# Differential attention in pairs of steps, and other orders of work in dt, output projection and convolution

## Chip, cores and metric

One core of one Trainium2 chip runs the whole program. The metric is the device time of one execution in microseconds.

## The reference, cut to what matters

A hidden state x of 512 tokens by 1024 features goes through two layers of a first kind and two of a second, all in float32.

```python
# first kind, per layer
h = rmsnorm(x, attn_norm_g); proj = h @ w_in
gm_u, gm_v, ssm_z, ssm_xbc, ssm_dt, q, k, v, gates = split_cols(proj, IN_SIZES)
y_a = spatial_gating(gelu(gm_u), gelu(gm_v))      # 512 wide
y_b = mamba2_mixer(ssm_z, ssm_xbc, ssm_dt)        # 1024 wide, 16 heads; xbc passes a convolution of 4 taps
y_c = diff_attention(q, k, v)                     # 4 heads
merged = g0 * (y_a @ w_a) + g1 * (y_b @ w_b) + g2 * (y_c @ w_c)    # g: sigmoid(gates)
x = x + merged @ w_out
x = x + ffn(rmsnorm(x, ffn_norm_g))               # 1024 -> 2 x 2816 -> 1024

# differential attention, per head and 128 queries, two score maps of 64 features
p = softmax(where(k_pos <= q_pos, q @ k.T / 8, -inf))
w = p[0] - lam * p[1]
out = rmsnorm(w @ v, subln_g) * (1 - lam_init)    # eps 1e-6 in the mean of squares

# second kind, per layer
y_mla = latent_attention(...) * silu(g_mla)       # 8 heads of 96
y_conv = B * conv3(C * c_h) * silu(g_conv)        # B, C, c_h: projections of 512
y_swa = window_attention(...) * silu(g_swa)       # 8 heads, window 128
x = x + concat(y_mla, y_conv, y_swa) @ w_out
```

## The kernel before

**Weight products.** Every dense product runs over *slabs*: a slab is a piece of weights of 8 tiles of 128 input features by 128 output features, which gives one 128 x 512 result. For float32 accuracy each operand is split in a high and a low part, and each of the 8 tiles takes three matmuls (`mm3`, L574 to L576: high by high, low by high, high by low), so 24 matmuls of 512 columns per slab. For that, SyncE's queue loads the slab into `w_raw` (four buffers, waits for a free one), ScalarE writes the high part (`split_hi`, L564), VectorE subtracts it for the low part (`split_lo`, L569), three slabs ahead of TensorE. `hi_ahead(s)` and `lo_ahead(s)` put the two halves of the split of slab s + 3 into the streams of ScalarE and VectorE. Activations are split likewise: the high tiles on ScalarE or VectorE, the low ones on VectorE or GpSimd (L558). Results go to four PSUM banks `pg` in turn (*units*), everything else that TensorE does to four banks `pm`, whose order `PM.take` fixes ahead of time (L346 to L356).

**Order.** The instruction stream of each engine is written out by hand, and the engines meet at semaphores only. An engine works its stream strictly in order. So the place of an instruction in its stream is what decides who waits.

**Differential attention.** It runs among 19 slabs (`FILLS1`), called fills, numbered n from 0. There are 16 steps (4 heads by 4 blocks of 128 queries); step n has 1 to 4 blocks of keys. After fill n TensorE computes the two score maps of step n (L2274) and then the transposes of the weights of step n - 2 (`LAG` 2, L655). VectorE, at step n: for each map mask, maximum, negation (L1578 to L1580), then its part of merging branch b (L1587 to L1597), then, after both exponentials, reciprocals, scaling and combination of the two maps to `w_ready` (L1604 to L1608), last the low half of a weight split. ScalarE, at step n: first the high half of a weight split, which waits for its transfer, then copies of V's product, gates, the copies of the transposed weights of step n - 2 (L1046), then the two exponentials (L1055). The product with V of head h (L2229) stands in the middle of fill 4(h + 1) + 2. At the end the sums of squares of the heads' outputs go over ScalarE to a square root with eps as bias, and VectorE takes the reciprocal.

**dt.** At the start of a layer of the first kind, a small product over the 8 tiles of h gives dt (L2088 to L2097). Before each tile TensorE waits until both its high and low part are there; ScalarE writes the high parts (`norm_act`), VectorE and GpSimd the low ones; VectorE's stream has a weight split ahead of the last two tiles in layer 0 (L1375). The convolution's slabs (xbc) follow dt.

**Output projection.** The first of its slabs waits tile by tile for high and low part of the merged branches (L2295). The last low tile comes from VectorE (L1635), the others from GpSimd.

**Second kind of layer.** Latent attention runs among fills too, two steps each (`maximum`, L1814, then `weights`). The first 12 fills are slabs of the short convolution and its gates, in threes: C, B, c_h. In VectorE's stream, after the attention of fill g: in fills 2, 5, 8, 11 `conv_tile(i, 0)` (C times c_h, first tap), in fills 3, 6, 9, 12 `conv_tile(i, 1)` (two taps) and `conv_tile(i, 2)`, with the product with B (L1802), which frees that unit's bank, the product with the gate (L1807), and `y_high`, a cast to the high part (L1832) that lets GpSimd subtract the low part. The normalization of window attention (`swa_norm`) stands in some of the later fills.

## Time and profile before

| | |
|---|---|
| median of 3 runs | 2549.91 us (2548.46 to 2550.89) |
| profiled execution | 2549.62 us, its span 2547.9 us |
| TensorE busy, matmuls | 2528.0 us (99%), 12345 matmuls |
| VectorE busy | 1600.4 us (63%) |
| ScalarE busy | 1172.1 us (46%) |
| GpSimd busy | 322.3 us (13%) |
| DMA | 221.93 MB, mean 87 GB/s |
| granted TensorE clock | full speed: mean 1.0 |

The span is the time from the first to the last record of the profiled execution. Its own time is a little longer. A matmul's duration in the rows is longer than the distance of its start from the next one's, as matmuls are pipelined and their ends are modelled: distances of starts give the pace. In rows of the timeline, brackets hold the idle time of the engine before the instruction and what ended it. The names of tiles are those of the memory that they share, so `arena`, `conv_in`, `rinv` and `sq` also stand for tiles laid over them: the exponentials are in `arena` or `sq`, the transposed weights in `conv_in` or `rinv`, and `rinv` holds most small statistics.

### The profile page before, as it was taken

The page shows a single profiled execution, that of the slowest core. Times are in us where ns is not written, and L with a number is a line of the kernel's source. Part 1 is how long each engine was busy: PE and PEld are TensorE (multiplying, and loading weights), DVE is VectorE, ACT ScalarE, POOL GpSimd, SP SyncE. Part 2 cuts the span into 40 slices and gives each one's busy share as a digit, 9 for nine tenths or more (in the row PEclk, how much of TensorE's full clock was granted, in tenths as well). Part 3 has the DMA queues.
Part 4 walks back from the last instruction along what each step waited for, and adds up shares of the span by engine and source line. Part 5 has one row for each costly group of instructions (what it writes and reads, how often), then busy time and mean ns, then how long its engine had stood idle before and what let it go on. Part 6 is the DMA issues. An engine that isn't in the chain of part 4 may idle for free.

```text
span 2547.9 us, 34401 instructions
## 1 busy us (share of the span) xinstructions
PE 2528.0 (99%) x12345; PEld 2057.2 (81%) x12345; DVE 1600.4 (63%) x2484; ACT 1172.1 (46%) x2124; POOL 322.3 (13%) x256
## 2 busy tenths in 40 slices
PE   8999999999999999999999999999999999999999
PEld 7887887788888887887877888888888777887777
DVE  6745767566777336638667557775345677647765
ACT  6434544434333235436353443333246555575463
POOL 1024200010111001225010201110010001210010
PEclk9999999999999999999999999999999999999999
DMA  6443342333333455442443333333324222332322
GB/s 130 104 83 67 86 89 75 63 103 91 99 97 91 103 104 89 92 79 71 91 84 63 85 92 95 95 99 94 101 81 106 83 66 61 87 95 75 83 61 73
DMA packets 417918, 221.93 MB, mean 87 GB/s; under 512 B 52704, under 2 KB 400896, under 8 KB 417536
## 3 DMA queue, kind: packets, MB, share of 16 engines
q1 hardware_dynamic: 417792, 220.26, 35.7%
q8 instruction: 78, 1.28, 0.2%
q14 instruction: 48, 0.39, 0.0%
HBM read 218.12 MB, written 2.10 MB: 86 GB/s over the span
## 4 chain that ended last, share of the span: by engine, by line
PE 94%; DVE 2%; DMA 1%; ACT 1%; issue 1%; SPq 0%; POOL 0%; ACTq 0%; DVEq 0%
PE pg L574 28%; PE pg L576 27%; PE pg L575 27%; PE pm L655 3%; PE pm L2393 1%; PE pm L2274 1%; DMA w_raw<-in_w_in_dram 1%; PE pm L2367 1%; PE pm L2229 1%; DVE w_lo L569 1%; PE pm L2177 1%; PE pm L2407 1%; PE pm L2434 1%; ACT w_hi L564 0%; PE pm L2180 0%
## 5 line engine op out<-in xcount | busy, mean ns | idle before, releaser
L569 DVE TENSOR_TENSOR w_lo<-w_raw,w_hi 128x1024 fp32r<-128x1024 f32 (+3 forms) x440 | 535.5, 1219 | 476.5 <-ACT w_hi L564 474.8
L574 PE MATMUL pg<-h_hi,w_hi 128*128 128x512 f32 x1856 | 737.7, 397 | 1.1 <-DVE conv_in L1802 0.8
L576 PE MATMUL pg<-h_hi,w_lo 128*128 128x512 f32 x1856 | 723.5, 390 | 0.0
L575 PE MATMUL pg<-h_lo,w_hi 128*128 128x512 f32 x1856 | 723.1, 390 | 0.0
L564 ACT ACTIVATE w_hi<-w_raw 128x1024 fp32r<-128x1024 f32 (+3 forms) x440 | 434.6, 988 | 620.5 <-DMA w_raw<-in_w_in_dram 273.5
L574 PEld LDWEIGHTS pg<-h_hi,w_hi 128*128 128x128 f32 x1856 | 348.9, 188 | 74.8 <-issue 5.9
L576 PEld LDWEIGHTS pg<-h_hi,w_lo 128*128 128x128 f32 x1856 | 348.4, 188 | 73.9
L575 PEld LDWEIGHTS pg<-h_lo,w_hi 128*128 128x128 f32 x1856 | 349.0, 188 | 69.0 <-issue 1.0
L574 PE MATMUL pg<-w_hi,h_hi 128*128 128x512 f32 (+2 forms) x448 | 167.4, 374 | 1.5 <-DVE w_lo L569 1.5
L575 PE MATMUL pg<-w_lo,h_hi 128*128 128x512 f32 (+2 forms) x448 | 165.1, 369 | 0.0
L576 PE MATMUL pg<-w_hi,h_lo 128*128 128x512 f32 (+2 forms) x448 | 165.0, 368 | 0.0
L1667 DVE SCALAR_TENSOR_TENSOR arena<-conv_in,par,arena 128x512 f32<-128x512 f32 x176 | 131.8, 749 | 15.2 <-DVE arena L1667 10.6
L574 PE MATMUL pg<-f_hi,w_hi 128*128 128x512 f32 x352 | 136.9, 389 | 0.0
L575 PE MATMUL pg<-f_lo,w_hi 128*128 128x512 f32 x352 | 136.9, 389 | 0.0
L576 PE MATMUL pg<-f_hi,w_lo 128*128 128x512 f32 x352 | 136.9, 389 | 0.0
L1103 ACT ACTIVATE arena<-conv_in,par 128x512 f32<-128x512 f32 x88 | 71.9, 817 | 124.8 <-DVE conv_in L1661 124.8
L558 POOL TENSOR_TENSOR f_lo<-arena,f_hi x44 | 56.9, 1292 | 519.1 <-DVE f_hi L1675 519.1
L1661 DVE TENSOR_TENSOR conv_in<-pg,rinv 128x512 f32<-128x512 f32 x88 | 60.8, 691 | 88.7 <-PE pg L576 79.5
L574 PE MATMUL pg<-nb_parts,w_hi 128*128 128x512 f32 x256 | 101.8, 398 | 0.0
L576 PE MATMUL pg<-nb_parts,w_lo 128*128 128x512 f32 x256 | 99.8, 390 | 0.0
L574 PEld LDWEIGHTS pg<-w_hi,h_hi 128*128 128x128 f32 x448 | 84.3, 188 | 14.8 <-issue 2.8
L576 PEld LDWEIGHTS pg<-w_hi,h_lo 128*128 128x128 f32 x448 | 84.3, 188 | 12.9
(405 smaller groups left out, 3762.7 us busy)
## 6 DMA issues: line engine op xcount, KB each, us to landing
w_raw<-in_w_in_dram SPq DMA_DIRECT2D x184, 512.0 KB, 5.0
w_raw<-in_ffn_w_up_dram SPq DMA_DIRECT2D x88, 512.0 KB, 3.7
w_raw<-in_w_out_dram SPq DMA_DIRECT2D x32, 512.0 KB, 3.8
w_raw<-in_ffn_w_down_dram SPq DMA_DIRECT2D x32, 512.0 KB, 3.8
w_raw<-in_w_branch_b_dram SPq DMA_DIRECT2D x16, 512.0 KB, 3.7
w_raw<-in_ffn_w_down_dram SPq DMA_DIRECT2D x16, 384.0 KB, 3.3
w_raw<-in_w_branch_a_dram SPq DMA_DIRECT2D x16, 256.0 KB, 2.8
w_raw<-in_w_branch_c_dram SPq DMA_DIRECT2D x16, 256.0 KB, 2.8
```

The lines of the kernel that those rows point to most:

```text
L558: return nc.gpsimd.tensor_tensor(lo, value, hi.bitcast(F32), ALU.subtract)
L564: nc.scalar.activation(w_hi[:, s % HI, 0:n], w_raw[:, s % RAW, 0:n], ACT.Copy).then_inc(hi_done, 1)
L569: nc.vector.tensor_tensor(w_lo[:, s % RAW, 0:n], w_raw[:, s % RAW, 0:n], w_hi[:, s % HI, 0:n].bitcast(F32), ALU.subtract)\
L574: nc.tensor.matmul(dst, l_hi, r_hi, start=start, stop=False)
L575: nc.tensor.matmul(dst, l_hi, r_lo, start=False, stop=False)
L576: return nc.tensor.matmul(dst, l_lo, r_hi, start=False, stop=stop)
L655: done = nc.tensor.transpose(dst, src, ident[0:src.shape[0], 0:src.shape[0]])
L1103: nc.scalar.activation(facc[:, j, :], conv_in[:, j, 4:4 + SEQ], ACT.Identity, bias=fconv_b[:, bass.ds(i, 1)], scale=fconv_w[:, i, 2:3]).th ...
L1661: nc.vector.tensor_tensor(conv_in[:, j, 4:4 + SEQ], unit_filled(dve, SL["up"] + j, UN["up"] + j, 4, it), inv[:, :], ALU.mult)\
L1667: nc.vector.scalar_tensor_tensor(facc[:, j, :], conv_in[:, j, 4 - a:4 - a + SEQ], fconv_w[:, i, 2 - a:3 - a], facc[:, j, :], ALU.mult, ALU ...
L2177: done = nc.tensor.matmul(bank[rows, c * P:(c + 1) * P], xdt[:, c, h * 64:h * 64 + 64], seg[:, h % 4, c, :], start=True, stop=c == 0)
L2229: done = nc.tensor.matmul(bank[:, kt * P:SEQ], qkv[:, kt, 1024 + h * P:1024 + (h + 1) * P], wt(h, kt), start=kt == 0, stop=kt == TT - 1)
```

## The change

Five things, all with the same results.

1. **Attention in pairs.** After an even fill n = 0, 2, ..., 14 TensorE computes the scores of steps n and n + 1; the transposes of steps n - 2 and n - 1 stand in the middle of fills 2, 4, ..., 16, after four of the eight tiles and behind the product with V where there is one. VectorE and ScalarE work pairs of steps at these fills; the merge of branch b stays one tile per fill. On ScalarE the copies of the transposed weights come first in a fill and the weight split last.
2. **Combination and sums.** Instead of scaling the first exponential by its inverse sum, VectorE scales the second by lam times the ratio of the two sums (one operation of up to 512 columns less per step). The output thereby stays multiplied by the first sum, which the normalization after it cancels; eps is multiplied by the square of this sum (`sub_eps`). The sums of squares go from PSUM over VectorE (`sums_left`), and one square root for all heads follows on ScalarE.
3. **dt.** TensorE computes the high-part products of tiles 0 to 6 first, then the low ones of all tiles, last the high one of tile 7. In layer 0, VectorE's weight split stands between the values and the low parts of the last two tiles (`between`), and ScalarE writes the last high tiles ahead of its weight split.
4. **Output projection.** In its first slab, of the last two tiles the two matmuls with the high activation come first, and the ones with the low activation last (`late`).
5. **Convolution.** `conv_tile(i, 1)` (the two taps) stays in fill 3 i + 3. The product with B moves to fill 3 i + 1 as `conv_gate`, as a product with the gate. The last product and the cast move from fill 3 i + 3 to 3 i + 4.

The diff, cut to its core:

```diff
--- before.py
+++ after.py
@@ -294,7 +294,9 @@
+        sub_eps = rinv[:, 160:176]
...
+        sum_first = sst.rearrange("p (n e) -> p n e", e=8)[:, :, 4]
@@ -343,15 +345,18 @@
+        SCORES_AT, W_AT = range(0, STEPS, 2), range(2, STEPS + 1, 2)
         for n in range(FILLS1):
...
+            if n in W_AT:
+                PM.take(("w_t", n - 2), 1)
+                PM.take(("w_t", n - 1), 1)
...
-            if n < STEPS:
+            if n in SCORES_AT:
...
-            if LAG <= n < STEPS + LAG:
-                PM.take(("w_t", n - LAG), 1)
+                PM.take(("score", n + 1), 2)
@@ -580,7 +585,7 @@
-        def slab_t(pe, s, u, m, it, a_hi, a_lo, kk, first=True, last=True, mu=None, ready=None, order=None):
+        def slab_t(pe, s, u, m, it, a_hi, a_lo, kk, first=True, last=True, mu=None, ready=None, order=None, late=(), ready_hi=None):
@@ -588,9 +593,17 @@
             for k in order:
+                if k in late:
+                    ready_hi(k)
+                    nc.tensor.matmul(bank, hi[:, k, :], a_hi(k), start=False, stop=False)
+                    nc.tensor.matmul(bank, lo[:, k, :], a_hi(k), start=False, stop=False)
+                    continue
...
+            for k in late:
+                ready(k)
+                done = nc.tensor.matmul(bank, hi[:, k, :], a_lo(k), start=False, stop=last and k == late[-1])
@@ -749,12 +762,14 @@
-        def norm_dve(dve, k, use, s, first, n):
+        def norm_dve(dve, k, use, s, first, n, between=None):
...
             for i in range(first, first + n):
...
+            if between is not None:
+                between()
             for i in range(first, first + n):
@@ -876,8 +891,8 @@
                     if tt == 2:
+                        norm_act(act, 6, 2)
...
-                        norm_act(act, 6, 2)
@@ -1014,7 +1029,6 @@
                 for n in range(FILLS1):
-                    hi_ahead(FILL0() + n)
@@ -1022,10 +1036,14 @@
-                    if n == SUMS_AT:
-                        u = PM["sub_first"]
-                        nc.scalar.activation(sub_sum[:, 0:DA_H - 1, :].rearrange("p h t -> p (h t)"), sums_of(pm_filled(act, u), TT * (DA_H - 1)), ACT.Copy)\
-                            .then_inc(pm_free[u % 4], 1)
+                    for k in (n - 2, n - 1) if n in W_AT else ():
+                        h, qi, u = k // TT, k % TT, PM[("w_t", k)]
+                        if h >= 2:
+                            act.wait_ge(pm_ready, PM[("pv", h - 2)] + 1)
+                        bank = pm_filled(act, u)
+                        for kt in range(qi + 1):
+                            done = nc.scalar.activation(wt(h, kt)[:, (qi - kt) * P:(qi - kt + 1) * P], bank[:, kt * P:(kt + 1) * P], ACT.Copy)
+                        done.then_inc(pm_free[u % 4], 1)
@@ -1036,36 +1054,26 @@
-                    if LAG <= n < STEPS + LAG:
...
-                    if n < STEPS:
-                        qi = n % TT
-                        if n >= 3:
-                            act.wait_ge(pm_ready, PM[("w_t", n - 3)] + 1)
+                    for k in (n, n + 1) if n in SCORES_AT else ():
+                        qi = k % TT
+                        if k >= 3:
+                            act.wait_ge(pm_ready, PM[("w_t", k - 3)] + 1)
...
-                            u, o = PM[("score", n)] + m, 8 * n + 2 * m
-                            act.wait_ge(S("neg_max"), past("neg_max") + 2 * n + m + 1)
-                            nc.scalar.activation(ee[n % 3][:, m, 0:(qi + 1) * P], pmb(u)[:, 0:(qi + 1) * P], ACT.Exp,
+                            u, o = PM[("score", k)] + m, 8 * k + 2 * m
+                            act.wait_ge(S("neg_max"), past("neg_max") + 2 * k + m + 1)
+                            nc.scalar.activation(ee[k % 3][:, m, 0:(qi + 1) * P], pmb(u)[:, 0:(qi + 1) * P], ACT.Exp,
...
-                                                 accum_out=sst[:, 8 * n + 4 + m:8 * n + 5 + m]).then_inc(pm_free[u % 4], 1)
...
+                                                 accum_out=sst[:, 8 * k + 4 + m:8 * k + 5 + m]).then_inc(pm_free[u % 4], 1)
...
+                    hi_ahead(FILL0() + n)
...
-                chain(nc.scalar.activation(sub_sum[:, 0:DA_H - 1, :].rearrange("p h t -> p (h t)"), sub_sum[:, 0:DA_H - 1, :].rearrange("p h t -> p (h t)"), ACT.Sqrt,
-                                           bias=eps[:, :], scale=1.0 / P))
-                u = PM["sub_last"]
-                nc.scalar.activation(sub_sum[:, DA_H - 1, :], sums_of(pm_filled(act, u), TT), ACT.Sqrt, bias=eps[:, :], scale=1.0 / P).then_inc(pm_free[u % 4], 1)
+                pm_left(act, PM["sub_last"])
+                nc.scalar.activation(sub_sum.rearrange("p h t -> p (h t)"), sub_sum.rearrange("p h t -> p (h t)"), ACT.Sqrt, scale=1.0 / P).then_inc(S("sub_rms"), 1)
@@ -1372,9 +1380,7 @@
-                if l == 0:
-                    lo_ahead(SL["gv"] + 1)
-                norm_dve(dve, l, PM["spread1"], SL["gv"], 6, 2)
+                norm_dve(dve, l, PM["spread1"], SL["gv"], 6, 2, (lambda: lo_ahead(SL["gv"] + 1)) if l == 0 else None)
@@ -1567,12 +1573,18 @@
+                def sums_left(name, first, n):
...
+                    u, part = PM[name], slice(TT * first, TT * (first + n))
+                    nc.vector.scalar_tensor_tensor(sub_sum.rearrange("p h t -> p (h t)")[:, part], sub_eps[:, part], P * EPS, sums_of(pm_filled(dve, u), TT * n), ALU.mult, ALU.add)\
+                        .then_inc(pm_free[u % 4], 1)
...
                 for n in range(FILLS1):
-                    if n < STEPS:
-                        qi = n % TT
+                    for k in (n, n + 1) if n in SCORES_AT else ():
+                        qi = k % TT
...
-                            u, o = PM[("score", n)] + m, 8 * n + 2 * m
+                            u, o = PM[("score", k)] + m, 8 * k + 2 * m
@@ -1596,19 +1608,22 @@
-                    if n < STEPS:
-                        w = (n % TT + 1) * P
+                    for k in (n, n + 1) if n in SCORES_AT else ():
+                        w = (k % TT + 1) * P
...
-                            pm_left(dve, PM[("score", n)] + m)
-                        o = 8 * n + 4
-                        chain(nc.vector.reciprocal(sst[:, o + 2:o + 4], sst[:, o:o + 2]))
-                        chain(nc.vector.tensor_scalar(sst[:, o + 3:o + 4], sst[:, o + 3:o + 4], lstat[:, 4:5], None, ALU.mult))
-                        e0, e1 = (ee[n % 3][:, m, 0:w] for m in range(2))
-                        chain(nc.vector.tensor_scalar(e0, e0, sst[:, o + 2:o + 3], None, ALU.mult))
+                            pm_left(dve, PM[("score", k)] + m)
+                        o = 8 * k + 4
+                        chain(nc.vector.reciprocal(sst[:, o + 3:o + 4], sst[:, o + 1:o + 2]))
+                        chain(nc.vector.tensor_scalar(sst[:, o + 3:o + 4], sst[:, o + 3:o + 4], sst[:, o:o + 1], lstat[:, 4:5], ALU.mult, ALU.mult))
+                        e0, e1 = (ee[k % 3][:, m, 0:w] for m in range(2))
...
+                    if n == STEPS:
+                        chain(nc.vector.tensor_tensor(sub_eps, sum_first, sum_first, ALU.mult))
...
-                pm_left(dve, PM["sub_last"])
+                    if n == SUMS_AT:
+                        sums_left("sub_first", 0, DA_H - 1)
+                sums_left("sub_last", DA_H - 1, 1)
+                dve.wait_ge(S("sub_rms"), past("sub_rms") + 1)
@@ -1799,12 +1814,16 @@
                     else:
-                        nc.vector.tensor_tensor(cv_row, cv_row, unit_filled(dve, SL2["fill"] + 3 * i + 1, u + 1), ALU.mult).then_inc(bank_free[(u + 1) % BANKS], 1)
...
-                        if i == 0:
-                            for j in range(4):
-                                unit_left(dve, gate_unit(j))
...
+                def conv_gate(i):
...
+                    u = UN2["fill"] + 3 * i
+                    if i == 0:
+                        for j in range(4):
+                            unit_left(dve, gate_unit(j))
+                    nc.vector.tensor_tensor(yconv[:, i, :], yconv[:, i, :], unit_filled(dve, SL2["fill"] + 3 * i + 1, u + 1), ALU.mult).then_inc(bank_free[(u + 1) % BANKS], 1)
@@ -1850,11 +1869,14 @@
+                        conv_tile(g // 3 - 1, 1)
+                    if g % 3 == 1 and 4 <= g <= CONV_FILLS + 1:
...
-                        conv_tile(i, 1)
...
+                    if g % 3 == 1 and g < CONV_FILLS:
+                        conv_gate(g // 3)
@@ -2087,13 +2109,17 @@
+                def dt_high(k):
...
+                    pe.wait_ge(S("h_hi_done"), past("h_hi_done") + k + 1)
+                    return nc.tensor.matmul(bank[0:3 * SSM_H, :], dtw[:, k, :], hh(k), start=k == 0, stop=k == KD - 1)
...
+                for k in range(KD - 1):
+                    dt_high(k)
...
-                    if k == KD - 1:
-                        nc.tensor.matmul(bank[0:SSM_H, :], dtw[:, k, 0:SSM_H], hl(k), start=False, stop=False)
-                    done = nc.tensor.matmul(bank[0:3 * SSM_H, :], dtw[:, k, :], hh(k), start=k == 0, stop=k == KD - 1)
-                    if k < KD - 1:
-                        done = nc.tensor.matmul(bank[0:SSM_H, :], dtw[:, k, 0:SSM_H], hl(k), start=False, stop=False)
+                    nc.tensor.matmul(bank[0:SSM_H, :], dtw[:, k, 0:SSM_H], hl(k), start=False, stop=False)
+                done = dt_high(KD - 1)
@@ -2256,6 +2282,11 @@
                         if n in PV1_AT and k == 3:
...
+                        if n in W_AT and k == 4:
+                            for step in (n - 2, n - 1):
+                                pe.wait_ge(S("w_ready"), past("w_ready") + step + 1)
+                                transposes(pe, PM[("w_t", step)], lambda bank: [(bank[:, kt * P:(kt + 1) * P], ee[step % 3][:, 0, kt * P:(kt + 1) * P])
+                                                                                for kt in range(step % TT + 1)])
@@ -2264,20 +2295,15 @@
-                    if n < STEPS:
-                        h, qi = n // TT, n % TT
+                    for step in (n, n + 1) if n in SCORES_AT else ():
+                        h, qi = step // TT, step % TT
...
-                            nc.tensor.matmul(take_pm(pe, PM[("score", n)] + m)[:, 0:(qi + 1) * P], q_t[r, h, qi * P:(qi + 1) * P],
+                            nc.tensor.matmul(take_pm(pe, PM[("score", step)] + m)[:, 0:(qi + 1) * P], q_t[r, h, qi * P:(qi + 1) * P],
...
-                    if LAG <= n < STEPS + LAG:
-                        k = n - LAG
-                        pe.wait_ge(S("w_ready"), past("w_ready") + k + 1)
-                        transposes(pe, PM[("w_t", k)], lambda bank: [(bank[:, kt * P:(kt + 1) * P], ee[k % 3][:, 0, kt * P:(kt + 1) * P])
-                                                                     for kt in range(k % TT + 1)])
@@ -2290,9 +2316,13 @@
+                def m_hi_ready(k):
+                    pe.wait_ge(S("m_hi_done"), past("m_hi_done") + k + 1)
...
-                        slab_t(pe, SL["out"] + j, UN["out"] + j, 4, it, h_parts(m_hi), h_parts(m_lo), KD, ready=tiles_ready(pe, "m") if j == 0 else None)
+                        slab_t(pe, SL["out"] + j, UN["out"] + j, 4, it, h_parts(m_hi), h_parts(m_lo), KD, ready=tiles_ready(pe, "m") if j == 0 else None,
+                               late=(KD - 2, KD - 1) if j == 0 else (), ready_hi=m_hi_ready)
```

## Rows read from the trace of the kernel before

**Rows 1.** The page's first part: busy time and instructions of each engine.

```profile
PE 2528.0 (99%) x12345; PEld 2057.2 (81%) x12345; DVE 1600.4 (63%) x2484; ACT 1172.1 (46%) x2124; POOL 322.3 (13%) x256
```

**Rows 2.** What TensorE waits for: line, waited for, us in total, times, longest us.

```profile
PE pg L2094 <- POOL h_lo L558: 2.6, 2, 2.4
...
PE pg L574 <- DVE m_lo L1635: 1.4, 2, 0.7
PE pm L2229 <- ACT rinv L1046: 1.1, 1, 1.1
PE pm L2229 <- ACT conv_in L1046: 1.0, 1, 1.0
PE pm L655 <- ACT sq L1218: 0.8, 2, 0.4
PE pg L574 <- DVE conv_in L1802: 0.8, 2, 0.4
```

**Rows 3.** Timeline of TensorE around one score group: start us, duration us, instruction.

```profile
387.44 0.39 PE L576 MATMUL pg<-h_hi,w_lo 128*128 128x512 f32 x1
387.76 1.13 PE L2274 MATMUL pm<-arena 64*128 64x512 f32 x4
...
389.01 0.48 PE L574 MATMUL pg<-h_hi,w_hi 128*128 128x512 f32 x1
389.32 0.40 PE L575 MATMUL pg<-h_lo,w_hi 128*128 128x512 f32 x1
```

**Rows 4.** Timeline of ScalarE at the second layer's late weights, waits in brackets.

```profile
1384.97 1.06 ACT L564 ACTIVATE w_hi<-w_raw 128x1024 fp32r<-128x1024 f32 x1 [5.25 <-DMA w_raw<-in_w_in_dram]
```

**Rows 5.** Timeline of VectorE through a step with four blocks of keys.

```profile
418.03 0.30 DVE L1578 TENSOR_TENSOR pm<-pm,c_pack 128x128 f32<-128x128 f32 x1 [0.84 <-PE pm L2274]
...
420.29 0.69 DVE L1593 TENSOR_TENSOR arena<-arena,pg 128x512 f32<-128x512 f32 x1
...
421.62 0.16 DVE L1604 RECIPROCAL rinv<-rinv 128x2 f32<-128x2 f32 x1
...
422.06 0.49 DVE L1607 TENSOR_SCALAR arena<-arena,rinv 128x512 f32<-128x512 f32 x1
422.59 0.75 DVE L1608 SCALAR_TENSOR_TENSOR arena<-arena,rinv 128x512 f32<-128x512 f32 x1
```

**Rows 6.** Timeline of TensorE: dt product and a later slab, then the second layer's.

```profile
43.24 0.43 PE L2094 MATMUL pg<-h_hi,dtw 128*48 128x512 f32 x1 [2.44 <-POOL h_lo L558]
...
60.38 0.39 PE L576 MATMUL pg<-h_hi,w_lo 128*128 128x512 f32 x1
60.84 0.50 PE L574 MATMUL pg<-h_hi,w_hi 128*128 128x512 f32 x1
...
968.10 0.40 PE L2093 MATMUL pg<-h_lo,dtw 128*16 128x512 f32 x1
```

**Rows 7.** The chain that ended last, around the fourth convolution slab: start us, us.

```profile
43.70 7.45 DMA arena<-in_gm_b_s_dram
...
59.65 1.15 DVE w_lo L569
```

**Rows 8.** Timeline of VectorE: last low tiles before dt and the output projection.

```profile
966.81 1.24 DVE L761 TENSOR_TENSOR h_lo<-h_val,h_hi 128x512 fp32r<-128x512 f32 x1 [0.70 <-ACT h_hi L750]
...
1466.75 0.68 DVE L1635 TENSOR_TENSOR m_lo<-arena,m_hi 128x512 fp32r<-128x512 f32 x1
```

**Rows 9.** Timeline of VectorE in fill 6 of latent attention.

```profile
2029.43 1.53 DVE L1800 SCALAR_TENSOR_TENSOR conv_in<-conv_in,par 128x512 f32<-128x512 f32 x2
2030.99 0.69 DVE L1802 TENSOR_TENSOR conv_in<-conv_in,pg 128x512 f32<-128x512 f32 x1
...
2033.21 0.30 DVE L1814 TENSOR_TENSOR pm<-pm,c_pack 128x128 f32<-128x128 f32 x1
```

**Rows 10.** Timeline of all engines where GpSimd runs beside VectorE's combination.

```profile
392.63 2.83 POOL L558 TENSOR_TENSOR yb_lo<-arena,nb_parts 128x512 fp32r<-128x512 f32 x2 [4.21 <-DVE nb_parts L1586]
...
394.37 1.65 DVE L1608 SCALAR_TENSOR_TENSOR arena<-arena,rinv 128x512 f32<-128x512 f32 x1
```

10 lines of the change are left out of this document (1 added, 9 removed).

## The prediction

> **What bounds the kernel now.** The page's first part comes first: TensorE is busy for 2528.0 of 2547.9 us [rows 1], so only its stalls and the cost of its interruptions can be won; no work of VectorE or ScalarE counts as such. The profiled execution took 2549.62 us, 1.7 us more than its span, and 0.3 us less than the median 2549.91; I add my terms to 2549.62.
>
> Next, what TensorE waits for [rows 2]. Six entries bear on the change: 2.6 us in the dt product, 1.4 us for the last low tile of the output projection, 1.1 and 1.0 us in the product with V of differential attention, and 0.8 and 0.8 us in the attention of the second kind of layer. These idle times are too small. A 512-column matmul is drawn with 0.39 us but the next one starts 0.23 us later [rows 3], so the first 0.16 us of a wait hide behind a drawn end. A wait costs its idle time and about 0.16 us.
>
> The same rows price an interruption. The first matmul of a score group starts 0.32 us after the product before it (0.23 is the pace), and after the group the second matmul of the product comes 0.31 us after the first: 0.09 + 0.08 = 0.17 us for leaving the weight products and coming back.
>
> **Part 1, scores in pairs.** Before, each of the fills 0 to 17 ended with scores, transposes or both: 18 interruptions. After, scores follow the eight even fills 0 to 14 and the transposes of two steps stand in the middle of the eight even fills 2 to 16: 16. Two fewer in each of two layers: 4 x 0.17 = 0.7 us. The matmuls stay the same.
>
> The product with V was late for this reason: on ScalarE the split of the weights three fills ahead stood at the head of each step and waited for its transfer, in the second layer until 1384.97, after 5.25 us idle [rows 4]; the copies of the transposed weights of attention were queued behind it, and TensorE came to the product half a fill after the last transposes. Now the copies stand first, the split last, and the last transposes of a head come a fill and a half to two fills ahead of its product (transposes in fills 4, 8, 12, 16, products in 6, 10, 14, 18). Both waits should vanish: 1.1 + 1.0 + 2 x 0.16 = 2.4 us.
>
> What the split loses must be covered. In an even fill it stands behind four exponentials, and on VectorE its second half stands behind the combination of two steps. The price is worked out from the largest step, four blocks of keys [rows 5], with fill end as zero. The first score is there at about 1.0 us (half of the 1.13 us of two scores in rows 3, and a lag; an estimate). Mask, maximum and negation of one step take 420.29 - 418.03 = 2.26 us, two steps 4.5. The merge takes 421.62 - 420.29 = 1.33. The combination took 0.44 (two small operations), 0.53 for scaling the first exponential, now gone, and 0.75: 1.19 now, 2.4 for two. Sum 1.0 + 4.5 + 1.3 + 2.4 = 9.2 us. TensorE wants the result in the middle of the fill after next: two score groups of up to 1.13 us, of which the smaller is less (1.9 together, an estimate), 24 matmuls of 0.227 us, half of 24 more, and 0.2 us of switching: 1.9 + 5.4 + 2.7 + 0.2 = 10.2. The cover is 1.0 us, and the second step of a pair is one block larger than the first, so more in truth. The low part of the weights follows at about 10.5 us and is wanted after three fills, past 13 us: covered by over 2 us. A transfer may now take over 8 us at an odd fill and over 12 at an even one before a copy or a split is late. So I take nothing off; should the cover be gone, see the second rival.
>
> The rest of part 1 (the eps term through the squared first sum, the sums added on VectorE, one more handover before the square root) costs one handover of some 0.3 us in the middle of fills that wait for nothing now; I cost it at 0, at most 0.5 us per layer.
>
> **Part 2, dt.** In the first layer TensorE waits 2.4 of the 2.6 us at 43.24. The new order lets the high parts go ahead and brings the last tile forward by one weight split: this place can gain between 0 and 2.9 us. But the next place does not move. TensorE starts the fourth convolution slab at 60.84 instead of 60.61 [rows 6], a wait of 0.23 us for the low part of its weights (59.65 to 60.80 in the chain [rows 7]), which hangs on taps, exponentials and a bias whose transfer was issued at 43.70 and took 7.45 us, to 51.15. The dt product was over six us before that. What dt gains, this wait gives back in full: 0. In the second layer the last low matmul starts at 968.10 [rows 6], right after its tile is done on VectorE (966.81 + 1.24 = 968.05) [rows 8]. Two matmuls stand from there to the end of the product in either order. Again 0. One thing here goes the wrong way: ScalarE now splits a weight slab after the last two tiles and not while it waits for them, so its later chain may move back by up to 1.05 us in the second layer. The slack of the same weight split is about 1 us there; I take 0 and keep 0.3 us for the range.
>
> **Part 3, output projection.** The last low tile is done at 1466.75 + 0.68 = 1467.43 [rows 8], and three matmuls follow it now, one afterwards. That moves 2 x 0.23 = 0.45 us in front of the wait in each layer: 0.9 us of the 1.4 + 0.3. The tile itself comes no sooner.
>
> **Part 4, convolution in the last two layers.** In fill 6 of the attention, VectorE does two taps (1.53 us from 2029.43), two products and a cast and gets to the next mask only at 2033.21 [rows 9]. Both waits follow: the bank that the product at 2030.99 frees, and an exponential that ends late. The change frees the bank in fill 4 already, and takes 0.69 + 0.69 + 0.4 = 1.8 us out of fill 6. Four waits (two per layer): 0.8 + 0.8 + 4 x 0.16 = 2.2 us. But fills 7 and 10 get these 1.8 us beside the normalization of the other attention, with little room left there: I take 2.0.
>
> **Sum.** 0.7 + 2.4 + 0 + 0.9 + 2.0 = 6.0 us: 2549.62 - 6.0 = 2543.6.
>
> **Rivals.** (a) GpSimd takes it back in part 4. In fills 7 and 10 the cast is now followed by GpSimd's subtraction while VectorE has two-input work left; such an operation took 1.65 us while GpSimd ran [rows 10], against 0.75 otherwise [rows 5]. 0.9 us at four places, with about half of each behind slack: 2.0 us, 2545.6. The Trainium skill (SBUF — State Buffer, section on the two separate sides) says that VectorE with two SBUF inputs and GpSimd lock each other out of a shared port for a whole instruction; these two durations agree. By that rule the delay at each place could be up to one whole GpSimd operation.
>
> (b) Slower: the paired chain on VectorE is too long. It decides when w_ready of the second step comes later than 10.2 us after the fill; each pair with three and four blocks then stalls TensorE by the excess, eight times in the kernel. To eat 6.0 us and lose 5.5 more takes an excess of 1.4 us, a chain of 11.6 us instead of 9.2, for instance if each of the four exponentials adds 0.6 us of handover: 2555. Against it: VectorE works on its merge while they run, and the second step of a pair covers itself in part.
>
> (c) The late transfers of the second layer are luck of this execution, or come back elsewhere: then 2.4 us are missing, 2546.0.
>
> (d) dt pays after all, since the wait at 60.84 has another cause: about 1.0 us more, 2542.6.
>
> (e) The edits do not do what they say, since other work ends at the same time as each removed wait: 2549.
>
> **Chances.** Forecast 0.50, a 0.16, b 0.06, c 0.15, d 0.08, e 0.05. A change of 0.2% is 5.1 us, about what a measurement of this kernel can tell from none; against 2549.91 that is 2544.8. Faster: 0.50 x 0.9, most of d, and some of a and c where their size is smaller: 0.64. Slower by over 0.2%: 0.06. The rest, 0.30, within. Forecast, a, c and d lie between 2542.6 and 2546.0; the runs of before scatter by 1.2 us about their middle (2548.46 to 2550.89), and some 0.5 us per layer of uncosted work stand on each side. So the range goes from 2540.5 to 2548.0, and leaves out b and e.
>
> **What would show it.** Right: the two waits for ScalarE before the product with V gone; waits for the convolution's bank and for the exponential gone in the last two layers; TensorE's last low matmul of the projection alone behind the tile; in the first layer a larger wait before the fourth convolution slab, by what the dt wait lost. Wrong: new waits at the transposes of pairs (for w_ready) or for banks that copies free, or a smaller wait at dt with an earlier start of the fourth slab.

## The result, and the profile after

The changed kernel takes 2539.63 us (median of 6, 2538.57 to 2540.97), the kernel before 2549.89 us beside it (2548.46 to 2552.31). The ratio is 0.9962, 95% interval 0.9952 to 0.9972. That is 10.3 us less, where 6.0 were forecast, and just outside the range (2540.5 to 2548.0). The ratio's interval, 2537.7 to 2542.8 us, reaches into the range, so it is the terms of the sum, read from the traces, that show where the forecast failed. The profiled execution took 2538.98 us against 2549.62, 10.6 us less.

The page of the changed kernel, its span and the first part (it answers to rows 1):

```profile
span 2537.3 us, 34371 instructions
...
PE 2520.4 (99%) x12345; PEld 2059.6 (81%) x12345; DVE 1587.3 (63%) x2458; ACT 1172.6 (46%) x2120; POOL 325.1 (13%) x256
```

The count of matmuls is the same; the span is 10.6 us shorter, VectorE's busy time by 13 us, which says little by itself, as VectorE is busy for 63% of the span only.

What TensorE waits for in the changed kernel: line, waited for, us in total, times, longest (it answers to rows 2; line numbers have moved, L574 is L579, L2229 is L2255, L1635 is L1650, L1802 is now L1826 and L1046 is L1045):

```profile
PE pm L2068 <- DMA arena<-in_norm_g_dram: 3.6, 1, 3.6
PE pm L2397 <- ACT arena L1237: 2.2, 2, 1.2
PE pg L579 <- DVE w_lo L574: 1.5, 1, 1.5
PE pg L2115 <- ACT h_hi L763: 1.5, 2, 1.3
PE pg L606 <- DVE m_lo L1650: 0.7, 2, 0.4
PE pg L2092 <- DVE x_t L1887: 0.5, 1, 0.5
PE pg L2121 <- POOL h_lo L563: 0.5, 1, 0.5
PE pg L579 <- ACT arena L1194: 0.3, 2, 0.2
```

Gone are both waits for ScalarE before the product with V, and in the last two layers the ones for the convolution's bank and for the exponential. The wait for the last low tile fell from 1.4 to 0.7 us. New is the second row: the product with V of *latent* attention waits twice for ScalarE's copies, about as long as what it replaced. The dt product still waits, 1.3 us for a high tile and 0.5 us for a low one.

Waits don't explain ten microseconds. So I compared the starts of the same TensorE instruction in both traces, at the borders of the stretches (the count of instructions up to each is the same):

| stretch | start before, us | start after, us | gain in the stretch, us |
|---|---|---|---|
| to the first convolution slab | 44.26 | 43.95 | 0.3, of it 0.2 in dt |
| to the fifth | 62.56 | 62.00 | 0.25 |
| to the first scores, first layer | 368.73 | 368.15 | 0.0 |
| to the end of its attention | 500.03 | 496.18 | **3.3** |
| past the output projection | 604.19 | 600.01 | 0.3 |
| to the first scores, second layer | 1292.66 | 1288.66 | -0.2 |
| to the end of its attention | 1437.95 | 1428.15 | **5.8** |
| past the output projection | 1474.43 | 1464.04 | 0.6 |
| to the end, both layers of the second kind | 2538.66 | 2528.08 | 0.2 |

Differential attention gave 9.1 us, of which the forecast had 3.1 (0.7 and 2.4). The second kind of layer gave 0.2 at most, of which the forecast had 2.0.

The timeline of TensorE in the changed kernel around a group of scores and one of transposes: start us, duration us, instruction:

```profile
380.20 0.39 PE L581 MATMUL pg<-h_hi,w_lo 128*128 128x512 f32 x1
380.52 1.77 PE L2305 MATMUL pm<-arena 64*128 64x384 f32 x8
382.22 0.50 PE L579 MATMUL pg<-h_hi,w_hi 128*128 128x512 f32 x1
382.56 0.40 PE L580 MATMUL pg<-h_lo,w_hi 128*128 128x512 f32 x1
...
390.29 0.39 PE L581 MATMUL pg<-h_hi,w_lo 128*128 128x512 f32 x1
390.52 0.49 PE L668 MATMUL pm<-c_pack,sq 128*128 128x128 f32 x3
390.85 0.60 PE L668 MATMUL pm<-c_pack,arena 128*128 128x128 f32 x4
391.20 0.48 PE L579 MATMUL pg<-h_hi,w_hi 128*128 128x512 f32 x1
391.52 0.40 PE L580 MATMUL pg<-h_lo,w_hi 128*128 128x512 f32 x1
```

Scores of steps with three and four blocks: entry 380.52 - 380.20 = 0.32 us after the last weight matmul (pace 0.23), then 1.70 us to the next one, which takes 0.34 before its successor starts: 0.09 + 1.70 + 0.11 = 1.90 us. Transposes: 0.23, then 0.68 for seven, then 0.32: 0.00 + 0.68 + 0.09 = 0.77 us, and 7 x 0.11 (three took 0.33, from 390.52 to 390.85) is 0.77. **A group of transposes costs what its transposes cost. A group of scores costs more than its scores**, and how much more the experiments show.

### The profile page after: what moved, and what is told of

Same layout as the page of the kernel before. It is cut to its first block, busy times and chain, and to the rows that moved or that the text cites. A ratio compares the mean times of both kernels' runs of the same rounds, so it can differ in the third digit from the quotient of the medians.

```text
span 2537.3 us, 34371 instructions
## 1 busy us (share of the span) xinstructions
PE 2520.4 (99%) x12345; PEld 2059.6 (81%) x12345; DVE 1587.3 (63%) x2458; ACT 1172.6 (46%) x2120; POOL 325.1 (13%) x256
## 3 DMA queue, kind: packets, MB, share of 16 engines
q8 instruction: 78, 1.28, 0.2%
## 4 chain that ended last, share of the span: by engine, by line
PE 95%; DVE 2%; ACT 1%; issue 1%; DMA 1%; SPq 0%; ACTq 0%; DVEq 0%
PE pg L579 28%; PE pg L581 28%; PE pg L580 28%; PE pm L668 3%; PE pm L2423 1%; DVE w_lo L574 1%; PE pm L2305 1%; PE pm L2397 1%; PE pm L2255 1%; PE pm L2203 1%; ACT w_hi L569 1%; PE pm L2437 1%; PE pm L2464 1%; PE pm L2206 0%; PE pm L2186 0%
## 5 line engine op out<-in xcount | busy, mean ns | idle before, releaser
L574 DVE TENSOR_TENSOR w_lo<-w_raw,w_hi 128x1024 fp32r<-128x1024 f32 (+3 forms) x440 | 540.0, 1228 | 508.6 <-ACT w_hi L569 506.5
L579 PE MATMUL pg<-h_hi,w_hi 128*128 128x512 f32 x1856 | 737.3, 397 | 0.3 <-ACT arena L1194 0.3
L579 PEld LDWEIGHTS pg<-h_hi,w_hi 128*128 128x128 f32 x1856 | 348.6, 188 | 77.3 <-issue 8.5
L579 PE MATMUL pg<-w_hi,h_hi 128*128 128x512 f32 (+2 forms) x448 | 167.4, 374 | 1.5 <-DVE w_lo L574 1.5
L1682 DVE SCALAR_TENSOR_TENSOR arena<-conv_in,par,arena 128x512 f32<-128x512 f32 x176 | 131.8, 749 | 15.2 <-DVE arena L1682 10.6
L579 PE MATMUL pg<-f_hi,w_hi 128*128 128x512 f32 x352 | 136.9, 389 | 0.0
L579 PE MATMUL pg<-nb_parts,w_hi 128*128 128x512 f32 x256 | 101.8, 398 | 0.0
L579 PEld LDWEIGHTS pg<-w_hi,h_hi 128*128 128x128 f32 x448 | 84.3, 188 | 14.8 <-issue 2.8
```

What stands on the lines that cost most here:

```text
L574: nc.vector.tensor_tensor(w_lo[:, s % RAW, 0:n], w_raw[:, s % RAW, 0:n], w_hi[:, s % HI, 0:n].bitcast(F32), ALU.subtract)\
L579: nc.tensor.matmul(dst, l_hi, r_hi, start=start, stop=False)
L1682: nc.vector.scalar_tensor_tensor(facc[:, j, :], conv_in[:, j, 4 - a:4 - a + SEQ], fconv_w[:, i, 2 - a:3 - a], facc[:, j, :], ALU.mult, ALU ...
```

## Experiments

Each edit stands on the changed kernel, if nothing else is said. Stretch is the distance of the same TensorE instructions as in the table; two traces agree in the attention stretches within 0.03 us where nothing differs, so this resolves far more than the medians, which can't tell differences of under about 1 us.

### What a score group costs

**Second step of a pair three matmuls later.** Eight score groups more per layer.

```diff
+                        if n - 1 in SCORES_AT and k == 1:
+                            scores(n)
                         if n in PV1_AT and k == 3:
...
-                    for step in (n, n + 1) if n in SCORES_AT else ():
+                    if n in SCORES_AT:
+                        scores(n)
```

> The changed kernel, with the scores of the second step of each pair moved from the end of fill n behind the first weight tile (three matmuls) of fill n + 1: eight score groups more per layer, 16 in all, nothing else moved. Theory P (the price sits on each group of score matmuls: 0.09 us to enter, 0.10 on the first score, 0.10 on the last, 0.11 on the way back, read from the changed kernel's trace): 16 x 0.4 = 6.4 us more, some 2546. Rival Q (my prediction's price of 0.17 us for any interruption of the weight products; the other gain came from waits): 16 x 0.17 = 2.7 us more, some 2542.3. Under P the attention stretch of each layer is 3.2 us longer without one idle record of TensorE over 0.2 us.

Measured: 2546.86 us (ratio to before 0.9987, 0.9978 to 0.9997), 7.2 us more than the changed kernel. Each attention stretch is 3.37 us longer, 0.42 us per group, and TensorE's waits there show no new row. The price hangs on the group, and it is 0.4 us, not 0.17. (The rest is a wait before the fourth convolution slab, below.)

**All 128 rows.** Both maps' matmuls read all rows of q and k, so both score maps hold the sum of the two. This kernel leaves the separate maps out; only its times are of use.

```diff
-                            r = slice(DA_D * m, DA_D * m + DA_D)
+                            r = slice(0, P)
```

> The changed kernel with every score matmul of differential attention over all 128 rows instead of the 64 of its map, so that both maps hold the sum of the two (this part of the computation is changed; columns and counts are the same). In latent attention of the same kernel, scores over 96 rows start without the 0.09 us and their columns come at the even pace. Theory H (the price of a score group is that of entering and leaving matmuls over half of the array's rows: 0.09 to enter, 0.10 on the first, 0.10 on the last, 0.02 on the way back): 0.31 us less for each of 16 groups, 5 us less, 2534.7. Rival (it is the price of these matmuls' four-byte operands, or of taking a bank): no change, 2539.6.

Measured: 2551.26 us (ratio to before 1.0004, 0.9994 to 1.0013), 11.6 us *more*; each attention stretch 5.55 us longer. Neither theory H nor its rival had that, but the timeline shows the mechanism. The same group on TensorE:

```profile
381.89 0.39 PE L581 MATMUL pg<-h_hi,w_lo 128*128 128x512 f32 x1
382.12 3.17 PE L2305 MATMUL pm<-arena 128*128 128x384 f32 x8
384.73 0.79 PE L579 MATMUL pg<-h_hi,w_hi 128*128 128x512 f32 x1
385.36 0.40 PE L580 MATMUL pg<-h_lo,w_hi 128*128 128x512 f32 x1
```

Entry is 382.12 - 381.89 = 0.23 now, the bare pace. From there to the next weight matmul 2.61 us, and 0.63 to the one after, 0.40 above pace: 0.00 + 2.61 + 0.40 = 3.01 us. With full rows the four score matmuls (two records each in the trace, called passes here) run one behind the other: the passes over 384 columns follow at 0.32 us, those over 512 at 0.43. With 64 rows, the two maps lie in two halves of the array and run side by side: the trace has their starts 7 ns apart, and the pairs of passes take 0.42, 0.32, 0.43 and 0.53 us, which is the same pace but for 0.10 us each on the first and the last. So half of 3.01, 1.50 us, is the bare time of the group with half rows; it took 1.90. **Entering, first, last and way back cost 0.40 us**, and with full rows they cost nothing. What I had not counted is that half rows also save half of the group: full rows cost 3.01 - 1.90 = 1.1 us more in a large group. Over small and large groups, 16 in all, 5.55 x 2 / 16 = 0.69 us. A control stands in the changed kernel itself, in latent attention, whose scores have 96 rows:

```profile
2011.97 0.39 PE L581 MATMUL pg<-h_hi,w_lo 128*128 128x512 f32 x1
2012.19 0.82 PE L2423 MATMUL pm<-arena 96*128 96x128 f32 x4
2012.85 0.49 PE L668 MATMUL pm<-c_pack,sq 128*128 128x128 f32 x3
```

Entry 2012.19 - 2011.97 = 0.22 us, and the four passes take 0.66 us at an even pace (0.11 per 128 columns): matmuls over 96 rows pay nothing. The Trainium skill (TensorEngine Tiling (Array Packing), Key Properties) says that changing the tiling mode drains TensorE, and that tiles work in parallel. The traces agree, and give the price here: 0.40 us for in and out. I had not weighed this rule in the prediction.

**Transposes directly ahead of the scores.** Seven interruptions fewer per layer.

```diff
-                        if n in W_AT and k == 4:
...
+                    for step in (n - 2, n - 1) if n in W_AT else ():
+                        pe.wait_ge(S("w_ready"), past("w_ready") + step + 1)
+                        transposes(...)
                     for step in (n, n + 1) if n in SCORES_AT else ():
```

> The changed kernel, with the transposes of steps n - 2 and n - 1 moved from the middle of fill n to its end, directly ahead of the scores of n and n + 1: seven interruptions fewer per layer, the score groups as many as before. Theory P (price at the score group, interruptions by transposes alone cost 0.09 to 0.10 us): at most 14 x 0.1 = 1.4 us less, minus what the change from transposes to scores costs (the change from scores to transposes cost 0.06 us on the first transpose before): 2538.2 to 2539.6. Rival Q (0.17 us for any interruption): 14 x 0.17 = 2.4 us less, 2537.2. Rival R (the weights then reach ScalarE's copies half a fill later and the product with V waits): slower than 2539.6, with a wait for L1046's successor before the product with V.

Measured: 2544.74 us (0.9978, 0.9969 to 0.9988), 5.1 us more; each stretch 2.3 us longer. Rival R was right that it is slower, but not about the place. The timeline of TensorE there:

```profile
393.90 0.60 PE L668 MATMUL pm<-c_pack,arena 128*128 128x128 f32 x4
394.43 1.72 PE L2304 MATMUL pm<-arena 64*128 64x128 f32 x8
396.07 0.50 PE L579 MATMUL pg<-nb_parts,w_hi 128*128 128x512 f32 x1
```

After seven transposes the small scores (steps of one and two blocks) take 396.07 - 394.43 = 1.64 us. In the changed kernel the same group starts at 394.11 and the weights follow after 0.86 us. The four banks of `pm` go round: the scores need the two that the transposes have just filled, and ScalarE has to copy them first. No row of TensorE's matmul waits shows this, as the score matmuls are drawn long enough to cover it, but the weight loads (PEld) for the last of the scores do, and ScalarE's copies end just before them (394.10 + 1.29 = 395.39):

```profile
394.10 1.29 ACT L1045 ACTIVATE conv_in<-pm 128x128 f32<-128x128 f32 x7 [4.22 <-PE pm L668]
...
395.45 0.29 PEld L2304 LDWEIGHTS pm<-arena 64*128 64x128 f32 x2 [0.39 <-ACT conv_in L1045]
```

Behind three transposes the large group takes no longer than before (2.25 us for both together, 0.34 + 1.91 apart), so saving the interruption itself is worth 0.01 us.

### ScalarE's order

**Weight split first again.**

```diff
                 for n in range(FILLS1):
+                    hi_ahead(FILL0() + n)
                     if n in PV1_AT:
...
-                    hi_ahead(FILL0() + n)
                     if n == STEPS - 1:
```

> The changed kernel with ScalarE's weight split back at the head of each fill of differential attention, ahead of the copies of the transposed weights. Theory A (the waits before the product with V, 0.2 us in the first layer and 0.2 + 1.2 + 1.3 us in the second, came from this order): they come back only where the copies are not already done; in the pair scheme the copies stand at even fills and the product comes 1.5 fills later, so a transfer that is late at an even fill delays the copies by up to 5 us without reaching the product: 0 to 2.7 us more, 2539.6 to 2542.3. Rival (the pairing alone removed them): 0 more, TensorE's start times equal within 0.1 us in both attention stretches.

Measured: 2549.34 us (0.9994, 0.9984 to 1.0003), 9.7 us more: nearly the whole gain of the change is gone. The stretches are 4.2 and 3.8 us longer. TensorE's waits in this kernel, and the timelines of ScalarE and TensorE at the largest:

```profile
PE pm L2305 <- ACT arena L1036: 3.2, 2, 1.9
...
PE pm L2305 <- ACT conv_in L1046: 1.1, 2, 0.7
```

```profile
467.67 1.06 ACT L569 ACTIVATE w_hi<-w_raw 128x1024 fp32r<-128x1024 f32 x1 [8.39 <-DMA w_raw<-in_w_in_dram]
468.63 0.58 ACT L1036 ACTIVATE arena<-pm 128x512 f32<-128x512 f32 x1
```

```profile
466.48 0.91 PE L2305 MATMUL pm<-arena 64*128 64x384 f32 x2
469.26 1.77 PE L2305 MATMUL pm<-arena 64*128 64x384 f32 x6 [1.87 <-ACT arena L1036]
```

The split sat waiting for its transfer for 8.39 us, until 467.67. The copy of the product with V (L1036) came behind it, at 468.63. TensorE had started on the scores at 466.48 and could take the third bank only at 469.26. I looked for the delay at the product with V, but there is none there: TensorE enters all eight of these products at the bare 0.23 us, although the old order is back. It came at the scores, because a pair takes all four banks of `pm`, the one of the product with V among them. So neither theory A nor its rival held. Within pairs the earlier transposes are enough to free the product with V, and ScalarE's order is what keeps the scores free. **Pairs without ScalarE's new order would be worth 1.1 us.** The new order without pairs was not tried.

**Attention alone.** Dt, projection and convolution as in the kernel before (their parts of the diff taken back).

> The kernel before with the attention part alone (pairs of steps, the combination, the sums, ScalarE's order); dt, output projection and convolution as before. The changed kernel's trace put 3.3 us of gain in the first layer's attention and 5.9 us in the second's: 9.2 us less than before, 2540.7. If parts only work together (a wait that one removes is covered by another's), less than 8 us.

Measured: 2541.63 us (0.9971, 0.9961 to 0.9981) beside 2549.09, 7.5 us less. Its attention stretches agree with the changed kernel's within 0.01 us, so the 9.1 us are there. Ahead of the fifth convolution slab this trace is 1.6 us longer than the changed kernel's, 0.4 of it up to the first slab, and the rest is not the wait that varies (below): it had none. After the idle time in dt the granted clock fell from 2.4 to 1.2 GHz (a mean of 0.55 of full speed from 44.0 to 47.5), and the starts of the 512-column matmuls lay 0.43 us apart there instead of 0.23:

```profile
43.04 0.43 PE L2111 MATMUL pg<-h_hi,dtw 128*48 128x512 f32 x1 [2.43 <-POOL h_lo L563]
...
44.34 0.63 PE L579 MATMUL pg<-h_hi,w_hi 128*128 128x512 f32 x1
44.77 0.63 PE L580 MATMUL pg<-h_lo,w_hi 128*128 128x512 f32 x1
```

The kernel before and the one with its dt order have the same idle time, 2.44 us in the former, and kept full speed. So a long wait in dt can cost over 1 us more in some executions; how often, three traces can't tell.

### Convolution in the last two layers

**Old order.**

```diff
-                    if g % 3 == 1 and 4 <= g <= CONV_FILLS + 1:
+                        i = g // 3 - 1
+                        conv_tile(i, 1)
                         conv_tile(i, 2)
...
-                    if g % 3 == 1 and g < CONV_FILLS:
-                        conv_gate(g // 3)
```

> The changed kernel with the convolution's order of the kernel before (product with B, last product and cast at fill 3 i + 3). Theory N (the change only moved the waits: 0.6 us each before fill 6's bank and exponential before, 1.2 us before the product with V of fill 8 after): the same time, 2539.6 within 0.5, with the waits of rows 2 for the bank (0.8 us) and the exponential (0.8 us) back and the wait for the copies of the transposed weights (2.2 us) gone. My prediction's part 4 instead: 2.0 us more, 2541.6.

Measured: 2541.12 us (0.9962, 0.9948 to 0.9976). The two layers' attention together is 0.3 us longer, the rest of the 1.5 us lies elsewhere and in the scatter. So part 4 gave 0.3 us at most. Both old waits of TensorE are back, and the new one of 2.2 us is gone:

```profile
PE pg L579 <- DVE conv_in L1817: 0.9, 2, 0.5
PE pm L668 <- ACT sq L1226: 0.8, 2, 0.4
```

Where the new one comes from, the changed kernel's timeline of all engines shows, and TensorE's:

```profile
2027.00 0.43 DVE L1851 CAST y_hi_cv<-arena 128x512 fp32r<-128x512 f32 x1
...
2027.51 1.27 POOL L563 TENSOR_TENSOR y_lo<-arena,y_hi_cv 128x512 fp32r<-128x512 f32 x1 [25.05 <-DVE y_hi_cv L1851]
...
2027.94 1.52 DVE L1799 TENSOR_TENSOR arena<-arena,rinv 128x640 f32<-128x640 f32 x1
```

```profile
2030.58 0.39 PE L581 MATMUL pg<-h_hi,w_lo 128*128 128x512 f32 x1
2032.01 0.65 PE L2397 MATMUL pm<-arena 128*64 128x512 f32 x2 [1.04 <-ACT arena L1237]
```

The normalization product of window attention (L1799) took 1.52 us while GpSimd subtracted, released by the cast just ahead of it. VectorE came to the next masks at 2029.84, and TensorE waited for the product with V: 2032.01 - 2030.58 - 0.23 = 1.2 us.

**Gate's product in fills 3 i + 2**, and **cast behind the normalization product**, one each:

```diff
-                    if g % 3 == 1 and g < CONV_FILLS:
+                    if g % 3 == 2 and g < CONV_FILLS:
                         conv_gate(g // 3)
```

> The changed kernel with the product of the gate with B (0.68 us) in fills 3 i + 2 instead of 3 i + 1. In the changed kernel VectorE's extra work behind fill 6's weights and ahead of fill 7's successor's masks is 3.6 us (2026.28 to 2029.84), and the product with V of fill 8 then waits 1.1 and 1.2 us beyond the pace, once per layer. Theory (VectorE's load in fill 7 sets this wait): the masks come 0.7 us earlier and the wait shrinks by 0.7 us per layer, 1.4 us less, 2538.2, unless fills 8 or 11, which get the work, show a wait of their own. Rival (the wait hangs on ScalarE's copies or a transfer): 0.

Measured: 2538.86 us (0.9955, 0.9939 to 0.9972); the wait shrank by 0.33 us per layer, not 0.7. The normalization product took 0.82 us there, but the operation behind it, L1801, took 1.39 us instead of 0.43: GpSimd's subtraction, now later, ran beside that one.

```diff
                         if g == SWA_NORM + late:
                             swa_norm(part)
+                    if g % 3 == 1 and 4 <= g <= CONV_FILLS + 1:
+                        i = g // 3 - 1
+                        dve.wait_ge(S("cv_free"), past("cv_free") + i + 1)
+                        y_high(4 + i)
```

> The changed kernel with the cast to the high part of the convolution's tile moved behind the normalization product of window attention in fills 7 and 10, so that GpSimd's subtraction no longer runs beside this product. Theory (rival (a) of the prediction: the product took 1.52 us beside GpSimd at 2027.94 and 2053.16, 0.82 us alone at 2035.68): the product takes 0.82 us again, the masks of the next fill come 0.7 us earlier and the wait before the product with V shrinks by 0.7 us per layer, 1.4 us less, 2538.2. Rival (the longer time is the operation's own in this place, or the delay moves to the masks, which then run beside GpSimd): 0.

Measured: 2538.67 us (0.9956, 0.9939 to 0.9972); the wait is 0.83 us per layer shorter. VectorE's timeline there:

```profile
2028.46 0.82 DVE L1799 TENSOR_TENSOR arena<-arena,rinv 128x640 f32<-128x640 f32 x1
2029.32 0.43 DVE L1801 TENSOR_TENSOR conv_in<-arena,par 128x256 f32<-128x256 f32 x1
2029.66 0.42 DVE L1851 CAST y_hi_cv<-arena 128x512 fp32r<-128x512 f32 x1
```

The product takes 0.82 us again. Rival (a) of the prediction was this mechanism, and it cost 0.7 us at this place, more than half of the wait. Both edits together, with another one in attention:

> The changed kernel with two separate edits that lie in different stretches. (1) In differential attention the product with V stands one weight tile later, directly ahead of the transposes of a pair: in fills 6, 10 and 14 one interruption less, three per layer. If leaving and coming back costs 0.09 us there (read from the changed kernel), each attention stretch is 0.3 us shorter; if the change from product to transposes costs as much as coming back, 0. (2) In latent attention the gate's product with B in fills 3 i + 2 and the cast behind the normalization product, the two edits of the runs before together: those gave 0.33 and 0.83 us per layer of a wait of 1.1 to 1.2 us. Theory (one wait, shortened by each microsecond that VectorE has less ahead of fill 8's masks): the wait is gone, 1.1 us per layer. In all 2539.6 - 2.2 - 0 to 0.6 = 2536.8 to 2537.4.

Measured: 2536.72 us (0.9955, 0.9938 to 0.9971). The wait is gone, 1.1 and 1.2 us. In attention the product with V ahead of the transposes gave 0.07 us per layer: once more, an interruption by matmuls over all rows is nearly free.

### dt and output projection

> The changed kernel with the dt product, ScalarE's and VectorE's order before it as in the kernel before. Theory D (the wait at the fourth convolution slab follows the dt product through the transfers issued behind it, so both steps, 0.2 and 0.25 us, belong to the change): the first convolution slab and the fifth start 0.2 and 0.45 us later, 2540.1. Theory T (the prediction's: the slab wait hangs on a transfer and gives the dt gain back): the first slab starts 0.2 us later, the fifth at the same time as in the changed kernel or as the transfers happen to land. In either case under 0.6 us in all.

> The changed kernel without the late low products in the first slab of the output projection. Theory O (the tile comes at the same time and 2 x 0.227 us of matmuls stand behind it): 0.45 to 0.6 us more per layer, with waits of 0.7 us each for the last low tile again as in rows 2; 0.9 to 1.2 us in all, 2540.6.

The edits take back the parts of the diff. With dt as before: 2539.72 us (0.9961, 0.9947 to 0.9975); the first convolution slab 0.3 us later, 0.2 of it in dt. With the projection as before: 2540.94 us (0.9965, 0.9952 to 0.9977), the two stretches 0.54 and 0.48 us longer, and the row of TensorE's waits is back:

```profile
PE pg L579 <- DVE m_lo L1650: 1.4, 2, 0.7
```

Dt gave only 0.2 us. One reason stands in the changed kernel's timeline of all engines (GpSimd's and VectorE's last low tiles of h):

```profile
40.68 2.20 POOL L563 TENSOR_TENSOR h_lo<-h_val,h_hi 128x512 fp32r<-128x512 f32 x1 [1.95 <-ACT h_hi L763]
...
41.65 1.77 DVE L776 TENSOR_TENSOR h_lo<-h_val,h_hi 128x512 fp32r<-128x512 f32 x1
```

They took 1.27 and 1.20 us in the kernel before and take 2.20 and 1.77 now, beside each other and beside VectorE's weight split. The Trainium skill (SBUF — State Buffer, SBUF: two separate sides) says that the two engines lock each other out here for a whole instruction. Latent attention agrees with it roughly (1.52 us above: the product ends 0.7 us after GpSimd's operation, and takes 0.82 us by itself). The dt product of the kernel before does not: there the two low tiles overlapped by 0.7 us (from 42.53 to 43.19) at full speed. GpSimd's end is confirmed by TensorE, which waited for that tile until 43.24. The next run tests the other reason: the values of the last two tiles stood behind a low part.

**Values of tiles 4 to 7 first, low parts next, weight split last** (first layer).

```diff
+                if l == 0:
+                    norm_dve(dve, l, PM["spread1"], SL["gv"], 4, 4)
+                    lo_ahead(SL["gv"] + 1)
```

> The changed kernel; in the first layer VectorE writes the values of tiles 4 to 7 of h first, then the low parts of 5 and 7, then the weight split. The last high and low tile should come 0.9 to 1.3 us earlier, so that the dt product ends about 0.9 us earlier (43.0 instead of 43.95), unless the weight split, which now ends at about 42.9, holds the first convolution slab. Theory T (the prediction's): what dt gains comes back before the fourth convolution slab, where the low part of the weights hangs on a parameter transfer: the fifth slab starts no earlier than in the changed kernel, 2539.6. Rival D (the transfers are issued earlier too, behind the same splits): 0.9 us less from there on, 2538.7.

Measured: 2539.27 us (0.9966, 0.9955 to 0.9978). The first convolution slab starts 1.1 us earlier, the fifth 0.1 us later than in the changed kernel. The wait before the fourth slab in TensorE's timeline, and what VectorE waited for:

```profile
60.39 0.50 PE L579 MATMUL pg<-h_hi,w_hi 128*128 128x512 f32 x1 [0.91 <-DVE w_lo L574]
```

```profile
51.01 0.74 DVE L1395 TENSOR_SCALAR arena<-pg,par 16x512 f32<-16x512 f32 x1 [5.96 <-DMA arena<-in_gm_b_s_dram]
```

**A counter of their own for the two slow parameter loads.**

```diff
-                dve.wait_ge(S("par_landed"), past("par_landed") + 16 * 15)
-                if l == 0:
-                    dve.wait_ge(S("tables_landed"), 16)
+                dve.wait_ge(S("par_landed"), past("par_landed") + 16 * 13)
```

> The kernel of the run before (values of tiles 4 to 7 first) in which, besides, the two loads gm_w_s and gm_b_s have a counter of their own: VectorE's first operation on dt and ScalarE's after it wait for the other 13 parameter loads alone, TensorE waits for the two where it uses them, and VectorE's wait for the rotary tables moves behind the convolution. There the dt product ended 1.05 us earlier and the slab wait took 1.22 us back. Theory T (that wait hangs on the slow parameter transfer, 43.5 to about 50.9): now VectorE starts on dt at 48 or before, the wait before the fourth convolution slab is gone, and the fifth slab starts 1.1 to 1.5 us earlier than there: about 2538.0. Rival (the wait hangs on the weights' own transfers or on ScalarE's exponentials): no change, 2539.3.

Measured: 2538.61 us (0.9955, 0.9940 to 0.9971). VectorE starts at 49.46 instead of 51.01, released by another load:

```profile
49.46 0.74 DVE L1393 TENSOR_SCALAR arena<-pg,par 16x512 f32<-16x512 f32 x1 [4.38 <-DMA par<-in_ssm_a_log_dram]
```

The wait is gone, here and in the run of everything below, and the 1.1 us of dt last to the first attention and, but for 0.4 us lost in the second layer and 0.1 behind it, to the end. So the prediction's reading was right: this wait hung on the parameter transfer and took back what dt gave. It also varies by itself. In the ten traces with the same code up to there (the changed kernel and the nine edits that touch nothing ahead of it) it was 0.0, 0.0, 0.27, 0.28, 0.34, 0.42, 0.78, 0.84, 1.26 and 1.36 us. It grows with the time at which the transfer lets VectorE start on dt: 50.26 and 50.90 us in the two without a wait, 52.34 in the longest. The changed kernel's profile has one of the two with none; its 0.25 us in the table is such a draw, not the change.

### Everything that helped

> Everything that helped, together: the changed kernel with the product with V directly ahead of the transposes, the gate's product in fills 3 i + 2, the cast behind the normalization product, the values of tiles 4 to 7 of h first, and the separate counter for the two late parameter loads. The gains lie in different stretches and should add: 0.1 (attention) + 2.2 (convolution) + 1.0 to 1.5 (dt): 2536.1, against 2539.6 for the changed kernel and 2549.9 for the kernel before. If the dt part gives nothing: 2537.2.

Measured: 2535.94 us (2535.65 to 2535.96), ratio to before 0.9944 (0.9930 to 0.9957), 3.7 us less than the changed kernel and 14.3 less than the one before. What TensorE still waits for most:

```profile
PE pm L2074 <- DMA arena<-in_norm_g_dram: 3.6, 1, 3.6
PE pg L579 <- DVE w_lo L574: 1.8, 2, 1.3
PE pg L606 <- DVE m_lo L1655: 0.9, 2, 0.5
```

## Why the prediction was wrong, point by point

- **Part 1, the interruption.** The failed step is "0.09 + 0.08 = 0.17 us for leaving the weight products and coming back", times the count of interruptions, and "The matmuls stay the same". Both numbers were read rightly in rows 3, but from a score group, and they leave out what lies *inside* the group: 0.10 on its first and 0.10 on its last pass. The price is 0.40 us per score group, and about 0.01 for a group of transposes. Before, 14 groups with transposes behind the scores cost 0.36 us each beyond their matmuls and two without 0.40, 5.9 us per layer; after, 8 x 0.40 + 8 x 0.015 = 3.3. The difference of 2.6 us stands where I had 0.34. Measured are 3.3 - 0.2 (the wait in fill 6) = 3.1 us in the first layer and 5.8 - 2.7 (the three waits of the second) = 3.1 in the second; of the 0.5 us left over in each, 0.4 stands in the weight products between the groups, whose starts follow each other after 0.228 us on average before and 0.227 after. Why stays open.
- **Part 1, the waits before the product with V.** 2.4 us forecast, 2.9 measured from the starts. The waits went, but which of the two reasons given removed them is only half shown: with the old order back in ScalarE's stream they stay away, so in pairs the earlier transposes are enough. What the new order does save, 8.0 us of waits for banks at the scores, was not seen. Rival (c) did not happen in any trace with the new order.
- **Part 1, the chain on VectorE.** Worked out as 9.2 us against 10.2. In the trace it runs from 380.43, the end of the fill, to 388.43 + 1.28 = 389.71, 9.3 us, and TensorE comes at 390.52, after 10.1. The sum came out right there partly by luck: the merge took 0.7 us instead of 1.3, the combination, beside GpSimd, 3.4 instead of 2.4. In the like pair of the next head, without GpSimd, the chain took 8.9 us. Rival (b) did not happen.
- **Part 2.** Nothing net, as forecast, since the parameter transfer takes it back. The place itself gained 0.2 us of the possible 2.9; with the values written earlier it gained 1.1 more, and none of it lasted until the transfer was out of the way. The larger wait before the fourth slab, named as a sign of being right, is missing from the changed kernel's own trace; of the nine other traces with this code eight have a wait of 0.27 to 1.36 us, and one has none. Rival (d) fell.
- **Part 3.** 0.9 us forecast, 1.0 measured.
- **Part 4.** 2.0 us forecast, 0.3 at most measured. "Both waits follow" held: they went, 2.5 us by the starts where 2.2 were forecast. The failed step is "with little room left there: I take 2.0", which costs the load in fills 7 and 10 at 0.2 us. In fill 7, which had the normalization, it made a wait of 1.1 and 1.2 us per layer, 2.35 in all; rival (a) was more than half of it.
- **Sum and range.** 0.7 became 6.2, 2.0 became 0.3, the rest was off by 0.6. The range left out the one term that had been read from a single kind of interruption: it was given no bound above. Rows for the other kinds (transposes alone, scores over 96 rows) stood in the same trace and would have pointed to the half rows.

## What to carry to other kernels

Price an interruption of TensorE by kind, from the start ahead of the group to the second start behind it, and subtract the matmuls at pace: small matmuls over all rows cost nothing extra, those over half of the array's rows cost 0.4 us per group, and so they belong together. When two groups are joined, count the banks: whoever frees a bank is then on the path, and its queue must not hold anything that waits for a transfer. And when work moves to another slot of an engine, ask what that slot holds already, and whether GpSimd will run beside it.
